# An expert's second block of rows is flipped and split in the middle of the first block's up product, and the gather into its buffer goes out ahead of the scatter

## The chip, the cores and the metric

The kernel runs on one core of one Trainium2 chip. The metric is the device time of one execution in microseconds (us). TensorE (PE in the rows, PEld for its weight loads) does matrix products and transposes, VectorE (DVE), ScalarE (ACT) and GpSimd (POOL) do elementwise work, SyncE (SP) starts most transfers. Each engine runs its own instructions in order; they meet through semaphores.

## The reference

One layer: a convolution branch and a pooling branch, a mixture of 64 experts over 1024 tokens, an embedding step, a norm. The change touches the expert part alone, which is this (each token goes to 8 of 64 experts; an expert's tokens are cut into blocks of 128 rows):

```python
def expert_block(acc, blk):
    tok, g, e = blk
    xb = xt[tok]
    hb = jax.nn.silu(xb @ w_e_gate[e]) * (xb @ w_e_up[e])
    yb = (hb @ w_e_down[e]) * g[:, None].astype(xb.dtype)
    return acc.at[tok].add(yb), None
```

`xt` is 1024 tokens by 1024, gate and up have 256 columns each, down is 256 by 1024. All is float32.

## The kernel before

A product in float32 is made of three: both operands are split into a rounded high part and a low rest, and high x high, high x low and low x high are summed in PSUM.

The expert stage is a loop over 32 pairs of experts, unrolled twice (`s` is 0 or 1), written out by hand for each engine. `plan_of` reads four numbers of the expert `e`: its first block `b`, its number of blocks `more` (1 or 2 in this data), how many further blocks came before (`behind`), and the first block two experts on (`ahead`). All first blocks use the row buffers `xg[0]` and `xg[1]` in turn; every further block uses `xg[2]`.

How the rows of one block come to TensorE: GpSimd gathers 128 rows into `xg` (L780). TensorE flips them with eight transposes into the PSUM bank X_T (`flip_rows`, L1044). ScalarE copies X_T rounded to `xh` (`round_rows`, L1322). VectorE subtracts `xh` from X_T to make `xl` (`split_rows`, L1686 and L1687). There is one X_T for all blocks, so a flip waits until the split of the flip before it is done (semaphore `x_split`).

TensorE's turn of expert `e`: flip the first block of expert e+1; first half of the up product of `e` (12 matmuls, L1056 to L1058; gate and up are one product 512 wide); flip the hidden rows of the block before (`flip_hidden`, L1050); second half of the up product; if there is a second block, flip its rows; down product of the block before (12 matmuls, L1069 to L1071). With a second block there follows: flip the hidden rows of the first block, the whole up product of the second (24 matmuls), the down product of the first.

Hidden rows: when an up product is done, ScalarE takes the sigmoid (L1330), VectorE makes `sgm` (L1696) and `hid` (L1699), TensorE flips `hid`, ScalarE rounds it (`hth`, L1326), VectorE splits it (`htl`, L1691), and the down product may run. Between these stand the rounding (ScalarE, L1338 `gu_hi`, L1342 `dn_hi`) and the splitting (VectorE, L1704 `gu_lo`, L1709 `dn_lo`) of the next weights, in pieces of 128x1024.

VectorE's turn of expert `e` before the change, in the order of its calls: `split_rows` of the next expert's first block, `split_hidden`, `split_up` pieces 0 and 1, `hide` (that is `sgm` and `hid`), `split_rows` of the second block if there is one, `split_up` pieces 2 and 3, two of `split_down`.

GpSimd's turn: once the next expert's first block is split, gather the first block of expert e+3. If `e` has one block and e+1 has two, gather the second block of e+1 now. Then scatter-add the finished rows. If `e` has two blocks, the next second block is gathered after that scatter.

Of the kernel before, what the change touches and what calls it, by code (L numbers as in the profile page):

```python
# [31 lines left out]
KC = D // P  # L32
# [25 lines left out]
def wait_at(eng, sem, value, gate):  # L58


    eng.wait_ge(sem, value)
    eng.sem_inc(gate, 1)
# [62 lines left out]
def build(nc, i, out):  # L125
# [314 lines left out]
    with ExitStack() as c:  # L440
# [31 lines left out]
        gu_rounded, gu_split = sem("gu_rounded"), sem("gu_split")  # L472
# [29 lines left out]
        def further(b, j):  # L502
            return nc.s_assert_within(b + j, 0, COLS - 2, skip_runtime_bounds_check_because=(
                "the experts' blocks are at most E + S * TOP_K / P together"))
# [142 lines left out]
        def _(pool):  # L647
# [127 lines left out]
            g = gates[2]  # L775
            def gather(q, b, count_sem, count):

                nc.gpsimd.tensor_copy(cur[q][:], table[:, bass.ds(b + 1, 1)]).then_inc(count_sem, 1)  # L778
                wait_at(pool, count_sem, count, g)
                nc.gpsimd.indirect_dma_start(xg[q][:], None, h2_d, bass.IndirectOffsetOnAxis(ap=cur[q][:], axis=0),  # L780
                                             bounds_check=S - 1, oob_is_err=False).then_inc(gathered[q], 16)
# [35 lines left out]
            with pool.Fori(0, E // 2) as r:  # L817
                for s in range(2):
                    e = r * 2 + s
                    b, more, behind, ahead = plan_of(pool, e)  # L820
                    next_more = plan_of(pool, e + 1)[1]
                    wait_at(pool, x_split, b + 2, g)
                    gather(1 - s, ahead, picked, e + 4)

                    with pool.If(more <= 1):
                        with pool.If(next_more > 1):
                            gather(2, further(b, 2), picked_x, behind + 1)

                    wait_at(pool, scattered[s], r * 16 + 16, g)
                    wait_at(pool, scattered[2], behind * 16 + 16, g)  # L830
                    scatter(s, s, b)
                    with pool.If(more > 1):
                        with pool.Fori(1, more) as j:
                            bj = further(b, j)
                            with pool.If(j < more - 1):
                                wait_at(pool, x_split, bj + 2, g)
                                gather(2, further(bj, 1), picked_x, behind + j + 1)
                            with pool.If(j >= more - 1):
                                with pool.If(next_more > 1):
                                    wait_at(pool, x_split, bj + 2, g)  # L840
                                    gather(2, further(bj, 2), picked_x, behind + j + 1)

                            wait_at(pool, scattered[1 - s], r * 16 + (16 * s + 16), g)
                            wait_at(pool, scattered[2], (behind + j) * 16, g)
                            scatter(1 - s, 2, bj)
# [12 lines left out]
        def _(pe):  # L858
# [183 lines left out]
            def flip_rows(q):  # L1042
                for k in range(KC):
                    last = nc.tensor.transpose(X_T[:, k * P:(k + 1) * P], xg[q][:, k * P:(k + 1) * P], ident[:])  # L1044
                last.then_inc(flipped, 1)
# [7 lines left out]
            def up(q, s, ks, last=None):  # L1053
                for k in ks:
                    x, w = slice(k * P, (k + 1) * P), slice(k * 2 * FF, (k + 1) * 2 * FF)
                    nc.tensor.matmul(G_P[q], xh[q][:, x], gh[s][:, w], start=(k == 0), stop=False)  # L1056
                    nc.tensor.matmul(G_P[q], xl[q][:, x], gh[s][:, w], start=False, stop=False)  # L1057
                    last = nc.tensor.matmul(G_P[q], xh[q][:, x], gl[s][:, w], start=False, stop=(k == KC - 1))  # L1058
                if k == KC - 1:
                    last.then_inc(upped, 1)  # L1060
# [22 lines left out]
            with pe.Fori(0, E // 2) as r:  # L1083
                for s in range(2):
                    e = r * 2 + s
                    b, more, behind, _ = plan_of(pe, e)
                    wait_at(pe, gathered[1 - s], (r + (1 + s)) * 16, g)
                    wait_at(pe, x_split, b + 1, g)
                    flip_rows(1 - s)
                    wait_at(pe, gu_split, r * 8 + (4 * s + 2), g)  # L1090
                    up(s, s, range(KC // 2))
                    flip_hidden(b)
                    wait_at(pe, gu_split, r * 8 + (4 * s + 4), g)
                    up(s, s, range(KC // 2, KC))
                    with pe.If(more > 1):
                        wait_at(pe, gathered[2], (behind + 1) * 16, g)
                        wait_at(pe, x_split, b + 2, g)
                        flip_rows(2)
                    wait_at(pe, dn_split, e * 2 + 2, g)
                    down(b, 1 - s)  # L1100
                    with pe.If(more > 1):
                        with pe.Fori(1, more) as j:
                            bj = further(b, j)
                            flip_hidden(bj)
                            wait_at(pe, x_split, bj + 2, g)
                            up(2, s, range(KC))
                            with pe.If(j < more - 1):
                                wait_at(pe, gathered[2], (behind + j + 1) * 16, g)
                                flip_rows(2)
                            wait_at(pe, dn_split, e * 2 + 4, g)  # L1110
                            down(bj, s)
# [70 lines left out]
        def _(act):  # L1182
# [168 lines left out]
            with act.Fori(0, E // 2) as r:  # L1351
                for s in range(2):
                    e = r * 2 + s
                    b, more, behind, _ = plan_of(act, e)

                    def round_next(ps):
                        for p in ps:
                            wait_at(act, gu_in[1 - s][p], (r + (1 + s)) * 16, g)
                            round_up(1 - s, p)

                    round_rows(1 - s, b)
                    wait_at(act, dn_in[s], r * 16 + 16, g)
                    for p in range(DOWN // PIECE):
                        round_down(s, p)
                    round_hidden(b)
                    round_next(range(2))
                    sigmoid(s, b)
                    with act.If(more > 1):
                        round_rows(2, b + 1)
                    round_next(range(2, PIECES))  # L1370
                    wait_at(act, scattered[s], r * 16 + 16, g)
                    read_y(s, b)
                    with act.If(more > 1):
                        with act.Fori(1, more) as j:
                            bj = further(b, j)
                            round_hidden(bj)
                            sigmoid(2, bj)
                            with act.If(j < more - 1):
                                round_rows(2, bj + 1)
                            wait_at(act, scattered[2], (behind + j) * 16, g)  # L1380
                            read_y(2, bj)
# [77 lines left out]
        def _(dve):  # L1459
# [263 lines left out]
            with dve.Fori(0, E // 2) as r:  # L1723
                for s in range(2):
                    e = r * 2 + s
                    b, more, _, _ = plan_of(dve, e)
                    split_rows(1 - s, b, e + 1)
                    split_hidden(b)
                    for p in range(2):
                        split_up(1 - s, p, r * 8 + (4 * s + 5 + p))  # L1730
                    hide(s, b)
                    with dve.If(more > 1):
                        split_rows(2, b + 1, e)
                    for p in range(2, 4):
                        split_up(1 - s, p, r * 8 + (4 * s + 5 + p))
                    for p in range(DOWN // PIECE):
                        split_down(s, p, e * 2 + (p + 1))
                    with dve.If(more > 1):
                        with dve.Fori(1, more) as j:
                            bj = further(b, j)  # L1740
                            split_hidden(bj)
                            hide(2, bj)
                            with dve.If(j < more - 1):
                                split_rows(2, bj + 1, e)
# [114 lines left out]
```

## Time and profile before

| what | value |
|---|---|
| median of three runs | 1973.97 us (1973.53 to 1982.3) |
| time of the profiled execution | 1975.51 us |
| its span | 1973.8 us |
| TensorE matmul busy | 1836.1 us, 93% |
| VectorE busy | 1328.9 us, 67% |
| mean granted clock of TensorE | 0.973 |

The span runs from the first to the last instruction of one profiled execution; the time has 1.7 us more around it. The expert loop takes from about 830 to 1780 us. Busy times are unions of an engine's instructions. A row of a timeline gives the start in us, the duration in us, engine, line, operation, the tile written and the tiles read, and in brackets the idle time of the engine just before with what ended it.

### The profile page before, as it was taken

Reading aid. Unit: us, or ns where it says so; the run is one execution under the profiler, and the core shown is the slowest. Engines: PE = TensorE matmul, PEld = TensorE weight load, DVE = VectorE, ACT = ScalarE, POOL = GpSimd, SP = SyncE. Lnnn points to the kernel's source line nnn. Section 1 sums busy time; section 2 is a strip of 40 time slices with the busy share of each in tenths; the row PEclk is TensorE's granted clock in tenths of the full one; section 3 lists DMA queues with packets and bytes.
Section 4 is the critical chain, followed back from the end, with each engine's and each line's share of the span. In section 5 each row is a group of like instructions: output and inputs, shape, how many; then the busy total and the mean of one; then the engine's idle time right before and its main releaser. Section 6 shows DMA issues by size and latency. Waiting matters only on the chain.

```text
span 1973.8 us, 32560 instructions
## 1 busy us (share of the span) xinstructions
PE 1836.1 (93%) x8372; PEld 1488.6 (75%) x8373; DVE 1328.9 (67%) x1552; ACT 859.7 (44%) x1044; POOL 864.5 (44%) x683
## 2 busy tenths in 40 slices
PE   4999999989899998899999999989999999998886
PEld 2888888868788766777878788877878777876765
DVE  6199999833864258776666767676586768664343
ACT  4101010124401122265656766676576666665434
POOL 3457677754565584344443433344334434341000
PEclk8999999999999999899999999999999999999888
DMA  3531112221333212698878999998799989875231
GB/s 111 176 138 43 53 43 85 96 90 65 113 133 112 96 36 99 257 324 301 265 225 272 331 289 302 289 313 264 226 304 297 310 277 302 268 215 175 79 128 43
DMA packets 114246, 372.29 MB, mean 189 GB/s; under 512 B 23968, under 2 KB 33312, under 8 KB 106016
## 3 DMA queue, kind: packets, MB, share of 16 engines
q1 hardware_dynamic: 83296, 293.88, 41.4%
q0 software_dynamic: 28608, 69.55, 15.6%
q10 hardware_dynamic: 2304, 8.39, 1.1%
q8 instruction: 20, 0.33, 0.1%
q14 instruction: 18, 0.15, 0.0%
HBM read 327.65 MB, written 82.10 MB: 208 GB/s over the span
## 4 chain that ended last, share of the span: by engine, by line
PE 60%; DVE 11%; issue 9%; ACT 9%; DMA 4%; ACTq 2%; POOL 2%; DVEq 0%; POOLq 0%; SPq 0%
PE bank L119 10%; PE bank L120 10%; PE bank L121 10%; PE bank L1056 5%; PE bank L1058 5%; PE bank L1057 5%; PE bank L1069 3%; PE bank L1071 3%; PE bank L1070 3%; ACT gu_hi L1338 3%; DVE xl L1687 2%; DMA xg<-h_rows,cur 2%; DMA dn_raw<-in_w_dn 2%; ACTq L498 2%; ACT dn_hi L1342 2%
## 5 line engine op out<-in xcount | busy, mean ns | idle before, releaser
L119 PE MATMUL bank<-x_hi,w_hi 128*128 128x512 f32 x832 | 331.4, 398 | 23.3 <-DVE x_lo L185 15.6
L788 POOL DMA_INDIRECT acc_rows<-y,cur x98 | 187.2, 1910 | 351.7 <-ACT y L1334 330.7
L1056 PE MATMUL bank<-gu_hi,xh 128*128 128x512 f32 x776 | 316.2, 407 | 15.4 <-DVE xl L1687 15.2
L120 PE MATMUL bank<-x_lo,w_hi 128*128 128x512 f32 x832 | 327.7, 394 | 0.0
L121 PE MATMUL bank<-x_hi,w_lo 128*128 128x512 f32 x832 | 327.3, 393 | 0.0
L1704 DVE TENSOR_TENSOR gu_lo<-gu_raw,gu_hi 128x1024 fp32r<-128x1024 f32 x260 | 306.7, 1220 | 22.8 <-ACT gu_hi L1338 21.5
L1058 PE MATMUL bank<-gu_lo,xh 128*128 128x512 f32 x776 | 303.9, 392 | 0.0
L1057 PE MATMUL bank<-gu_hi,xl 128*128 128x512 f32 x776 | 303.2, 391 | 0.0
L1475 DVE SCALAR_TENSOR_TENSOR bank<-a_buf,c_w_dw,bank 128x1024 f32<-128x1024 f32 x232 | 276.8, 1278 | 0.0
L1338 ACT CAST gu_hi<-gu_raw 128x1024 fp32r<-128x1024 f32 x260 | 259.9, 1053 | 0.0
L119 PEld LDWEIGHTS bank<-x_hi,w_hi 128*128 128x128 f32 x832 | 158.7, 191 | 61.2 <-issue 20.2
L120 PEld LDWEIGHTS bank<-x_lo,w_hi 128*128 128x128 f32 x832 | 158.6, 191 | 33.7 <-issue 1.2
L121 PEld LDWEIGHTS bank<-x_hi,w_lo 128*128 128x128 f32 x832 | 158.5, 190 | 33.4
L1056 PEld LDWEIGHTS bank<-gu_hi,xh 128*128 128x128 f32 x776 | 145.8, 188 | 46.4 <-issue 21.0
L283 POOL TENSOR_SCALAR w_hi<-w_raw 128x1024 fp32r<-128x1024 f32 x60 | 65.3, 1088 | 258.6 <-PE bank L121 241.2
L1058 PEld LDWEIGHTS bank<-gu_lo,xh 128*128 128x128 f32 x776 | 145.6, 188 | 31.4
L780 POOL DMA_INDIRECT xg<-h_rows,cur x100 | 128.3, 1283 | 90.7 <-POOL cur L778 83.1
L1057 PEld LDWEIGHTS bank<-gu_hi,xl 128*128 128x128 f32 x776 | 146.3, 188 | 25.8
L1069 PE MATMUL bank<-dn_hi,hth 128*128 128x512 f32 x392 | 157.6, 402 | 6.5 <-DVE htl L1691 6.3
L1071 PE MATMUL bank<-dn_lo,hth 128*128 128x512 f32 x392 | 154.7, 395 | 0.0
L1070 PE MATMUL bank<-dn_hi,htl 128*128 128x512 f32 x392 | 154.1, 393 | 0.0
L1709 DVE TENSOR_TENSOR dn_lo<-dn_raw,dn_hi 128x1024 fp32r<-128x1024 f32 x128 | 150.8, 1218 | 0.0
(279 smaller groups left out, 3043.1 us busy)
## 6 DMA issues: line engine op xcount, KB each, us to landing
gu_raw<-in_w_gu SPq DMA_DIRECT2D x256, 512.0 KB, 5.7
dn_raw<-in_w_dn SPq DMA_DIRECT2D x64, 1024.0 KB, 8.3
w_raw<-in_w_mix SPq DMA_DIRECT2D x60, 512.0 KB, 3.5
acc_rows<-zeros SPq DMA_DIRECT2D x18, 512.0 KB, 5.7
acc_t<-acc_rows SPq DMA_DIRECT2D x16, 512.0 KB, 5.7
res<-in_x SPq DMA_DIRECT2D x8, 512.0 KB, 7.2
ga_d<-stage ACTq DMA_DIRECT2D x8, 512.0 KB, 2.6
gb_d<-stage ACTq DMA_DIRECT2D x8, 512.0 KB, 2.6
```

What stands on the lines that cost most here:

```text
L119: nc.tensor.matmul(o, wh[:, cols], x_hi[:, k, t], start=(i == 0), stop=False)
L120: nc.tensor.matmul(o, wh[:, cols], x_lo[:, k, t], start=False, stop=False)
L121: last = nc.tensor.matmul(o, wl[:, cols], x_hi[:, k, t], start=False, stop=(i == len(ks) - 1))
L1056: nc.tensor.matmul(G_P[q], xh[q][:, x], gh[s][:, w], start=(k == 0), stop=False)
L1057: nc.tensor.matmul(G_P[q], xl[q][:, x], gh[s][:, w], start=False, stop=False)
L1058: last = nc.tensor.matmul(G_P[q], xh[q][:, x], gl[s][:, w], start=False, stop=(k == KC - 1))
L1069: nc.tensor.matmul(o, hth[:, x], dh[s][:, w], start=(f == 0), stop=False)
L1070: nc.tensor.matmul(o, htl[:, x], dh[s][:, w], start=False, stop=False)
L1071: last = nc.tensor.matmul(o, hth[:, x], dl[s][:, w], start=False, stop=(f == 1))
L1338: nc.scalar.copy(gh[s][:, w], rg[s][:, w]).then_inc(gu_rounded, 1)
L1475: nc.vector.scalar_tensor_tensor(out=dst, in0=src, scalar=w, in1=slots[2 + s], op0=ALU.mult, op1=ALU.add).then_inc(tap, 1)
L1704: nc.vector.tensor_tensor(gl[s][:, w], rg[s][:, w], gh[s][:, w], ALU.subtract).then_inc(gu_split, 1)
```

## The change

The flip, the rounding and the splitting of the second block's rows move ahead. On TensorE the flip stands between the two halves of the first block's up product, where it stood between that product and the down product. On ScalarE the rounding stands before the first two pieces of the next weights, on VectorE the split before the first two pieces and before `hide`. On GpSimd, in an expert with two blocks, the gather of the next second block is issued as soon as the second block's rows are split, ahead of the first block's scatter.

```diff
+                    with pool.If(more > 1):
+                        wait_at(pool, x_split, b + 3, g)
+                        with pool.If(more > 2):
+                            gather(2, further(b, 2), picked_x, behind + 2)
+                        with pool.If(more <= 2):
+                            with pool.If(next_more > 1):
+                                gather(2, further(b, 3), picked_x, behind + 2)
 
                     wait_at(pool, scattered[s], r * 16 + 16, g)
                     wait_at(pool, scattered[2], behind * 16 + 16, g)
...
-                            with pool.If(j >= more - 1):
-                                with pool.If(next_more > 1):
-                                    wait_at(pool, x_split, bj + 2, g)
-                                    gather(2, further(bj, 2), picked_x, behind + j + 1)
...
                     flip_hidden(b)
-                    wait_at(pe, gu_split, r * 8 + (4 * s + 4), g)
-                    up(s, s, range(KC // 2, KC))
                     with pe.If(more > 1):
                         wait_at(pe, gathered[2], (behind + 1) * 16, g)
                         wait_at(pe, x_split, b + 2, g)
                         flip_rows(2)
+                    wait_at(pe, gu_split, r * 8 + (4 * s + 4), g)
+                    up(s, s, range(KC // 2, KC))
                     wait_at(pe, dn_split, e * 2 + 2, g)
                     down(b, 1 - s)
...
                     round_hidden(b)
+                    with act.If(more > 1):
+                        round_rows(2, b + 1)
                     round_next(range(2))
                     sigmoid(s, b)
-                    with act.If(more > 1):
-                        round_rows(2, b + 1)
                     round_next(range(2, PIECES))
...
                     split_hidden(b)
+                    with dve.If(more > 1):
+                        split_rows(2, b + 1, e)
                     for p in range(2):
                         split_up(1 - s, p, r * 8 + (4 * s + 5 + p))
                     hide(s, b)
-                    with dve.If(more > 1):
-                        split_rows(2, b + 1, e)
```

Below is TensorE's order around the end of the first block's up product, before the change (`xg_440` holds the second block's rows; L61 is a wait).

```order
L1056 MATMUL bank<-gu_hi_415,xh_425 128x512
L1057 MATMUL bank<-gu_hi_415,xl_428 128x512
L1058 MATMUL bank<-gu_lo_417,xh_425 128x512
L1095 COMPARE_AND_BRANCH
L61 ISA
L61 REGISTER_ALU
L1044 MATMUL bank<-ident,xg_440 128x128 x8
L1095 UNCONDITIONAL_BRANCH
L61 ISA
L61 REGISTER_ALU
L1069 MATMUL bank<-dn_hi_422,hth 128x512
```

The same engine after the change, in the middle of that up product (all lines of the changed file from here on are 7 higher).

```order
L1063 MATMUL bank<-gu_hi_415,xh_425 128x512
L1064 MATMUL bank<-gu_hi_415,xl_428 128x512
L1065 MATMUL bank<-gu_lo_417,xh_425 128x512
L1057 MATMUL bank<-ident,hid 128x128 x2
L1100 COMPARE_AND_BRANCH
L61 ISA
L61 REGISTER_ALU
L1051 MATMUL bank<-ident,xg_440 128x128 x8
L1100 UNCONDITIONAL_BRANCH
L61 REGISTER_ALU
L1063 MATMUL bank<-gu_hi_415,xh_425 128x512
L1064 MATMUL bank<-gu_hi_415,xl_428 128x512
```

The eight transposes and the waits ahead of them now stand directly behind the flip of the hidden rows, and twelve matmuls later in the old order stand behind them.

VectorE's order in the same turn before the change, from the split of the hidden rows on (`gate_443` and `xl_430` are the second block's).

```order
L1691 TENSOR_TENSOR htl<-bank,hth 128x256
L61 ISA
L1704 TENSOR_TENSOR gu_lo_418<-gu_raw_414,gu_hi_416 128x1024
L61 REGISTER_ALU
L1704 TENSOR_TENSOR gu_lo_418<-gu_raw_414,gu_hi_416 128x1024
L1696 SCALAR_TENSOR_TENSOR sgm<-bank,gate_441,sgm 128x256
L1699 TENSOR_TENSOR hid<-bank,sgm 128x256
L1732 COMPARE_AND_BRANCH
L61 REGISTER_ALU
L1686 ISA
L1686 COPY gate_443<-xg_440 128x1
L1687 TENSOR_TENSOR xl_430<-bank,xh_427 128x1024
```

And after it.

```order
L1736 COMPARE_AND_BRANCH
L61 REGISTER_ALU
L1693 ISA
L1693 COPY gate_443<-xg_440 128x1
L1694 TENSOR_TENSOR xl_430<-bank,xh_427 128x1024
L1736 UNCONDITIONAL_BRANCH
L61 ISA
L1711 TENSOR_TENSOR gu_lo_418<-gu_raw_414,gu_hi_416 128x1024
L61 REGISTER_ALU
L1711 TENSOR_TENSOR gu_lo_418<-gu_raw_414,gu_hi_416 128x1024
L1703 SCALAR_TENSOR_TENSOR sgm<-bank,gate_441,sgm 128x256
L1706 TENSOR_TENSOR hid<-bank,sgm 128x256
```

The split of the second block's rows, which stood behind `sgm` and `hid`, stands ahead of the two weight pieces and of both.

## Rows read from the trace of the kernel before

**Rows 1.** The page: its head, and TensorE's group of high-part up matmuls (count behind x).

```profile
span 1973.8 us, 32560 instructions
...
L1056 PE MATMUL bank<-gu_hi,xh 128*128 128x512 f32 x776 | 316.2, 407 | 15.4 <-DVE xl L1687 15.2
```

**Rows 2.** Window: length; busy PE, PEld, DVE, ACT, POOL; granted clock; DMA share, GB/s.

```profile
880.00:1780.00 900.00, 864.60 (x4197) 708.16 (x4196) 638.21 (x813) 571.86 (x719) 363.41 (x364) 1.00 0.89 282
```

**Rows 3.** TensorE's waits in the expert loop: total, times, longest in us.

```profile
PE bank L1056 <- DVE xl L1687: 15.2, 25, 0.8
PE bank L1044 <- DMA xg<-h_rows,cur: 12.1, 7, 2.8
PE bank L1069 <- DVE htl L1691: 6.3, 6, 2.5
```

**Rows 4.** Timeline of TensorE: an expert with two blocks, after one with one.

```profile
1186.17 1.03 PE L1044 MATMUL bank<-ident,xg 128*128 128x128 f32 x8
...
1189.78 0.38 PE L1050 MATMUL bank<-ident,hid 128*128 128x128 f32 x2
...
1192.75 1.03 PE L1044 MATMUL bank<-ident,xg 128*128 128x128 f32 x8
...
1197.45 0.47 PE L1056 MATMUL bank<-gu_hi,xh 128*128 128x512 f32 x1 [0.67 <-DVE xl L1687]
...
1205.73 1.03 PE L1044 MATMUL bank<-ident,xg 128*128 128x128 f32 x8
...
1215.04 1.03 PE L1044 MATMUL bank<-ident,xg 128*128 128x128 f32 x8
```

**Rows 5.** Timeline of VectorE and ScalarE in the same turn.

```profile
1191.09 1.21 DVE L1687 TENSOR_TENSOR xl<-bank,xh 128x1024 fp32r<-128x1024 f32 x1
...
1192.72 2.36 DVE L1704 TENSOR_TENSOR gu_lo<-gu_raw,gu_hi 128x1024 fp32r<-128x1024 f32 x2
...
1193.91 1.02 ACT L1322 CAST xh<-bank 128x1024 fp32r<-128x1024 f32 x1
...
1195.00 0.48 DVE L1696 SCALAR_TENSOR_TENSOR sgm<-bank,gate,sgm 128x256 f32<-128x256 f32 x1
...
1195.62 0.42 DVE L1699 TENSOR_TENSOR hid<-bank,sgm 128x256 f32<-128x256 f32 x1
...
1196.09 1.22 DVE L1687 TENSOR_TENSOR xl<-bank,xh 128x1024 fp32r<-128x1024 f32 x1
1197.22 2.35 DVE L1704 TENSOR_TENSOR gu_lo<-gu_raw,gu_hi 128x1024 fp32r<-128x1024 f32 x2
```

**Rows 6.** Timeline of an expert with two blocks that follows one with two.

```profile
1406.95 1.02 ACT L1322 CAST xh<-bank 128x1024 fp32r<-128x1024 f32 x1 [0.98 <-issue]
...
1408.29 1.21 DVE L1687 TENSOR_TENSOR xl<-bank,xh 128x1024 fp32r<-128x1024 f32 x1
...
1408.30 0.38 PE L1050 MATMUL bank<-ident,hid 128*128 128x128 f32 x2
...
1411.27 1.03 PE L1044 MATMUL bank<-ident,xg 128*128 128x128 f32 x8
...
1415.95 0.47 PE L1056 MATMUL bank<-gu_hi,xh 128*128 128x512 f32 x1 [0.66 <-DVE xl L1687]
```

**Rows 7.** Timeline around two second-block flips that wait for their gather.

```profile
1101.33 0.38 PE L1050 MATMUL bank<-ident,hid 128*128 128x128 f32 x2
...
1107.00 1.06 PE L1044 MATMUL bank<-ident,xg 128*128 128x128 f32 x8 [2.52 <-DMA xg<-h_rows,cur]
...
1110.67 0.38 PE L1050 MATMUL bank<-ident,hid 128*128 128x128 f32 x2
...
1610.00 1.50 PE L1044 MATMUL bank<-ident,xg 128*128 128x128 f32 x8 [2.77 <-DMA xg<-h_rows,cur]
```

**Rows 8.** Busy time by stretch behind TensorE's waits of 2.52 and 2.77 us (columns as in 2).

```profile
1107.00:1112.00 5.00, 5.00 (x27) 4.24 (x28) 4.49 (x7) 3.82 (x5) 1.35 (x3) 1.00 1.05 323
...
1610.00:1613.00 3.00, 3.00 (x12) 2.63 (x13) 0.89 (x4) 1.38 (x2) 1.07 (x2) 0.58 1.03 295
```

More of the change, by code:

```diff
@@ L835, in _ @@
                             with pool.If(j < more - 1):
-                                wait_at(pool, x_split, bj + 2, g)
-                                gather(2, further(bj, 1), picked_x, behind + j + 1)
-                            with pool.If(j >= more - 1):
-                                with pool.If(next_more > 1):
-                                    wait_at(pool, x_split, bj + 2, g)
-                                    gather(2, further(bj, 2), picked_x, behind + j + 1)
+                                wait_at(pool, x_split, bj + 3, g)
+                                with pool.If(j < more - 2):
+                                    gather(2, further(bj, 2), picked_x, behind + j + 2)
+                                with pool.If(j >= more - 2):
+                                    with pool.If(next_more > 1):
+                                        gather(2, further(bj, 3), picked_x, behind + j + 2)
                             wait_at(pool, scattered[1 - s], r * 16 + (16 * s + 16), g)
```

## The prediction

> **What bounds the kernel now.** I read the page first, then busy time by stretch, then TensorE's waits in the expert loop, then the timeline of single turns. The page counts 776 high-part up matmuls [rows 1]; a block has eight, so there are 97 blocks for 64 experts, and 33 experts have a second block. In the loop TensorE is busy for 864.6 of 900 us at a granted clock of 1.00, that is at its 2.4 GHz level [rows 2]. No other engine is near that, so the loop lasts as long as TensorE's own work plus its waits. Those are few [rows 3]: 25 waits (15.2 us) of the second block's up product for `xl`, and 7 (12.1 us) of a flip for its gathered rows. These two are what the change can remove. The third row, 6.3 us, belongs to late down weights, which it does not touch.
>
> The cost of a wait is a little more than its idle time, since the matmul pipeline drains. A turn with one block takes 1215.04 - 1205.73 = 9.31 us, the turn with two before it 1205.73 - 1186.17 = 19.56 [rows 4]. Two blocks without a wait would be 18.62, so the idle 0.67 cost 0.94 us. In all, the removable waits are worth 25 x 0.94 + 12.1, some 36 us.
>
> **What the change moves, and what it runs into.** The same rows show why the flip of the second block stood so late. X_T is one bank. The flip may start only when VectorE has split the next expert's first block out of it. In the turn of rows 4 and 5 that split, the first `xl`, runs from 1191.09 to 1192.30; the flip came at 1192.75, just behind it, covered by the second half of the up product. In the new order TensorE arrives at this flip when the flip of the hidden rows is done, at 1189.78 + 0.38 = 1190.16. It then stands for 2.3 us with twelve matmuls queued behind the waiting transposes that need nothing but weights long since split. Where a turn with two blocks follows another such turn, VectorE is less behind: the first `xl` ends at 1408.29 + 1.21 = 1409.50 and TensorE arrives at 1408.68 [rows 6], a wait of 0.8 us. I went through all 33 turns this way. 19 follow a turn with one block, where `xl` ends 0.9 to 2.6 us after TensorE's arrival; 13 follow one with two (0.5 to 0.85); only the loop's first turn has it done in time.
>
> The second cost is VectorE's order. The split of the second block now stands ahead of two weight pieces and of `sgm` and `hid`, and the flip of `hid` is what TensorE wants next after the down product. I lay the new turn out from T, the start of the second block's flip, with durations from the old one:
>
> - flip 1.03, and ScalarE's `xh` starts 0.13 behind it (1193.91 after 1192.75 + 1.03) [rows 4, 5]: T + 1.16.
> - an idle VectorE starts `xl` 1.34 after `xh` started (1406.95, 1408.29) [rows 6]: T + 2.50. It is idle there, for the pieces queued behind need ScalarE's `gu_hi`, which is now behind `xh` too.
> - the next weight piece 1.13 later (1196.09, 1197.22), two of them 2.28 (1192.72 to 1195.00), `sgm` to `hid` 0.62, `hid` 0.42 [rows 5]: T + 6.95.
> - TensorE resumes 0.14 after VectorE's end (1197.45 against 1196.09 + 1.22) [rows 4, 5]: the flip of `hid` starts at T + 7.09, the second block's up product about 0.14 later, at T + 7.2.
>
> TensorE by itself would be there sooner. From the old flip to the first matmul of the second block's product is 1197.45 - 1192.75 = 4.70 with its wait of 0.94 in it [rows 4], so 3.76 without, and the half product that now stands behind the flip adds 2.8 (from the flip of the hidden rows at 1189.78 to the old flip at 1192.75 are 2.97 us, less 0.14 for the hidden flip's own share). That makes T + 6.6, so `hid` is late by about 0.6 us. The wait on `xl` is gone, and a wait on `hid` stands in its place.
>
> **The sum, by kind of turn** (start of the second block's product, new against old):
>
> - after a turn with one block, gather in time, 12 turns: T = 1192.30 + 0.14 = 1192.44, product at 1199.65 against 1197.45: 2.2 us later each, 26.4 us.
> - after a turn with two, 13 turns: T = 1409.64, product at 1416.85 against 1415.95: 0.9 each, 11.7 us.
> - after a turn with one block, gather late, 7 turns. All seven waits for gathered rows are of this kind, the first at 1107.00, the seventh at 1650.17. The gather is issued in the turn before, in code that is not moved, so the rows land when they did and T stays 1107.00. The old product started at about 1110.67 + 0.14 = 1110.81 [rows 7], the new one at 1114.2: 3.4 each. The waiting flip now has 2.8 us less work in front of it. One of the seven also waited for down weights and has 0.5 to lose: 6 x 3.4 + 0.5 = 20.9 us.
> - the loop's first turn: nothing.
>
> That is 59.0 us, with the removed waits already in it. The gather that is issued ahead of the scatter serves the 13 turns after a turn with two blocks. None of the seven waits is of that kind, so it is worth nothing; nor does it cost, for the scatter behind it waits for the down product's copy, which comes later still. Its price without that cover is the issue, about 2 us a turn on GpSimd alone.
>
> **The clock.** Behind the wait of 2.77 us the granted clock was 0.58 over 3 us, which is the 1.2 GHz level for most of it, and the flip took 1.50 instead of 1.03; behind 2.52 us it stayed 1.00 [rows 7, 8]. In the seven late turns TensorE will now stand from 1101.33 + 0.38 to 1107.00, 5.3 us, and no less than 3.4 in the others. I take it that these lose the clock: 0.47 us on the flip, and about half of what twelve slower matmuls add, since the wait on `hid` absorbs 0.6: some 1.1 each, 7 us. The twelve waits of 2.3 us lie below both rows and I count no loss.
>
> The Trainium skill (TensorE: Matmul & The Clock Gate, Part 1: The HAM clock gate) says that the throttled state is the default one and that activity releases it. By that rule alone every longer wait would be followed by slow matmuls, which is rival C; the trace agrees for 2.77 us and not for 2.52.
>
> Together 66 us on the profiled execution's 1975.51. That one lies 1.5 us above the median of 1973.97, so the forecast for the median is 1974 + 66 = 2040 us.
>
> **Rivals.**
>
> - B, only the wait on X_T is new. If ScalarE and VectorE run closer than the old rows and `hid` comes as early as TensorE, 32 x 0.6 = 19 us fall away: 2021. For it: `hid` is not among the large waits of the old loop [rows 3]. Against: another 1.3 us of VectorE's work now stand ahead of it.
> - C, the clock falls behind all 19 longer waits: 12 x 1.1 = 13 us more, 2053, and up to 2065 if the wait on `hid` hides none of it.
> - D, faster: X_T is free when TensorE comes, the flip hides, and the removable 36 us go: 1938. It decides at the end of the first `xl`: that must come 2.1 us earlier in the 19 turns and 0.8 in the 13. For it only that VectorE is idle for a third of the loop; against it that this idle time lies in the second halves of turns with two blocks, and nothing ahead of the first `xl` is changed.
> - E, gains and losses cancel: 1964 to 1984. It would need VectorE to be half as far behind as the rows show.
>
> **Chances.** The forecast 0.62, B 0.12, C 0.14, D 0.07, E 0.05. The range for eight in ten, 2012 to 2066, covers B, the forecast and C; what lies below it is D and E. A run of three tells a change of about 0.5% (10 us) from none: faster 0.07, same 0.05, slower 0.88.
>
> **What would show it.** In the changed profile TensorE's waits should have flips of `xg` waiting for `xl` some 20 times or more with 2.3 and 1 us each, flips waiting for the gather six or seven times with 3.5 to 5.5 us, flips of `hid` waiting some 30 times with about 0.5 us, and no up product waiting for `xl`. Turns with two blocks should be 20.5 us after a turn with two and 21.8 after a turn with one. Turns with one block should stay at 9.31 to 9.9. The prediction is wrong if VectorE's first `xl` starts before TensorE's flip of the hidden rows in turns that follow one block.

## The result, and the profile after

The changed kernel took 2052.91 us in the median of four runs (2045.21 to 2056.72), against 1975.56 for the kernel before in the same comparison: a ratio of 1.038, 95% interval 1.034 to 1.042. The profiled execution took 2052.72 us, its span is 2051.1.

First TensorE's waits in the expert loop, the view of [rows 3], now of the changed kernel (total us, times, longest; all lines of the loop are 7 higher here).

```profile
PE bank L1051 <- DMA xg<-h_rows,cur: 50.5, 12, 5.4
PE bank L1051 <- DVE xl L1694: 26.8, 20, 2.6
PE bank L1057 <- DVE hid L1706: 6.6, 12, 0.6
PE bank L1057 <- issue: 4.1, 7, 0.7
```

The 25 waits of the up product for `xl` are gone. In their place flips (L1051) wait for `xl`, 20 times, and for gathered rows, 12 times instead of 7 and for 50.5 us instead of 12.1; the flip of the hidden rows (L1057) waits for `hid`. The waits put down to "issue" in the last row are of the same flip, in the same place of other turns. Every one of the 33 turns with two blocks now has a wait in front of its second flip (20, 12, and one of 0.2 us in the loop's first turn, put down to "issue") but none in front of the second block's product.

One turn after a turn with one block, TensorE's transposes only, as in [rows 4]:

```profile
1143.01 1.03 PE L1051 MATMUL bank<-ident,xg 128*128 128x128 f32 x8
...
1146.63 0.38 PE L1057 MATMUL bank<-ident,hid 128*128 128x128 f32 x2
...
1149.19 1.06 PE L1051 MATMUL bank<-ident,xg 128*128 128x128 f32 x8 [2.19 <-DVE xl L1694]
...
1156.30 0.41 PE L1057 MATMUL bank<-ident,hid 128*128 128x128 f32 x2 [0.56 <-DVE hid L1706]
...
1164.81 1.03 PE L1051 MATMUL bank<-ident,xg 128*128 128x128 f32 x8
```

VectorE in that turn, the view of [rows 5]:

```profile
1145.47 2.38 DVE L1716 TENSOR_TENSOR dn_lo<-dn_raw,dn_hi 128x1024 fp32r<-128x1024 f32 x2
1147.78 0.14 DVE L1693 COPY gate<-xg 128x1 f32 x1
1147.84 1.21 DVE L1694 TENSOR_TENSOR xl<-bank,xh 128x1024 fp32r<-128x1024 f32 x1
1148.97 0.41 DVE L1698 TENSOR_TENSOR htl<-bank,hth 128x256 fp32r<-128x256 f32 x1
1151.63 0.15 DVE L1693 COPY gate<-xg 128x1 f32 x1 [2.25 <-ACT xh L1329]
1151.70 1.22 DVE L1694 TENSOR_TENSOR xl<-bank,xh 128x1024 fp32r<-128x1024 f32 x1
1152.83 2.35 DVE L1711 TENSOR_TENSOR gu_lo<-gu_raw,gu_hi 128x1024 fp32r<-128x1024 f32 x2
1155.10 0.48 DVE L1703 SCALAR_TENSOR_TENSOR sgm<-bank,gate,sgm 128x256 f32<-128x256 f32 x1
1155.73 0.42 DVE L1706 TENSOR_TENSOR hid<-bank,sgm 128x256 f32<-128x256 f32 x1
```

TensorE comes to the second flip at 1147.01. VectorE is still busy with the `dn_lo` pieces of the turn with one block until 1147.85 and frees X_T at 1149.05; the flip starts 0.14 later. Then VectorE stands idle for 2.25 us until ScalarE has rounded the new rows, and works without a pause to `hid`, which ends at 1156.15. From the flip to the flip of `hid` are 1156.30 - 1149.19 = 7.11 us. The turn lasts 21.80, where the like turn before lasted 19.56 [rows 4].

A turn after a turn with two blocks ([rows 6]), and one whose gather is late ([rows 7]):

```profile
1445.98 1.03 PE L1051 MATMUL bank<-ident,xg 128*128 128x128 f32 x8
...
1450.94 1.06 PE L1051 MATMUL bank<-ident,xg 128*128 128x128 f32 x8 [0.93 <-DVE xl L1694]
...
1458.05 0.41 PE L1057 MATMUL bank<-ident,hid 128*128 128x128 f32 x2 [0.56 <-DVE hid L1706]
...
1466.62 1.03 PE L1051 MATMUL bank<-ident,xg 128*128 128x128 f32 x8
...
1408.14 1.94 PE L1051 MATMUL bank<-ident,xg 128*128 128x128 f32 x8 [5.10 <-DMA xg<-h_rows,cur]
1417.23 0.38 PE L1057 MATMUL bank<-ident,hid 128*128 128x128 f32 x2
```

The first has 0.93 in front of the flip and 0.56 in front of `hid`, 20.64 us in all. In the second the flip takes 1.94 instead of 1.03, and the flip of `hid` comes 9.09 after it, without a wait in its brackets: now TensorE itself is late. The view by stretch shows why (columns: window: length; busy PE, PEld, DVE, ACT, POOL; granted clock; DMA share, GB/s).

```profile
1149.20:1156.30 7.10, 6.54 (x33) 5.25 (x33) 4.70 (x8) 5.52 (x7) 1.44 (x3) 1.00 0.83 288
1408.10:1411.10 3.00, 2.96 (x11) 2.76 (x12) 0.00 (x0) 0.90 (x1) 0.12 (x1) 0.50 0.76 277
1411.10:1414.10 3.00, 3.00 (x9) 2.32 (x8) 2.65 (x4) 2.01 (x3) 0.62 (x1) 0.53 0.08 31
1414.10:1417.20 3.10, 3.10 (x15) 2.53 (x14) 2.53 (x4) 2.27 (x3) 1.32 (x2) 1.00 0.60 181
```

Behind the wait of 2.19 us the clock stayed at 1.00. Behind 5.10 us it was at half, the 1.2 GHz level, for most of six microseconds. Of all 33 turns, 14 had a granted clock below 1.00 (0.68 to 0.83) between the second flip and the flip of `hid`; all 14 follow a turn with one block.

### The profile page after: what moved, and what is told of

It is laid out like the page before. It is cut to its first block, busy times and chain, and to the rows that moved or that the text cites. A ratio compares the mean times of both kernels' runs of the same rounds, so it can differ in the third digit from the quotient of the medians.

```text
span 2051.1 us, 32697 instructions
## 1 busy us (share of the span) xinstructions
PE 1859.1 (91%) x8372; PEld 1506.3 (73%) x8373; DVE 1325.5 (65%) x1552; ACT 864.5 (42%) x1044; POOL 859.4 (42%) x683
## 4 chain that ended last, share of the span: by engine, by line
PE 58%; DVE 11%; issue 9%; ACT 8%; DMA 5%; POOL 2%; ACTq 2%; DVEq 1%; POOLq 1%; SPq 0%
PE bank L119 9%; PE bank L121 9%; PE bank L120 9%; PE bank L1063 5%; PE bank L1064 4%; PE bank L1065 4%; DMA xg<-h_rows,cur 4%; ACT gu_hi L1345 3%; PE bank L1078 2%; PE bank L1076 2%; PE bank L1077 2%; PE bank L1051 2%; DVE xl L1694 1%; ACTq L498 1%; DVE lane_id L1667 1%
## 5 line engine op out<-in xcount | busy, mean ns | idle before, releaser
L788 POOL DMA_INDIRECT acc_rows<-y,cur x98 | 175.6, 1792 | 358.4 <-ACT y L1341 319.5
L1063 PE MATMUL bank<-gu_hi,xh 128*128 128x512 f32 x776 | 323.9, 417 | 0.0
L1065 PE MATMUL bank<-gu_lo,xh 128*128 128x512 f32 x776 | 309.5, 399 | 0.0
L1064 PE MATMUL bank<-gu_hi,xl 128*128 128x512 f32 x776 | 309.3, 399 | 0.0
L1051 PE MATMUL bank<-ident,xg 128*128 128x128 f32 x784 | 111.6, 289 | 77.6 <-DMA xg<-h_rows,cur 50.5
L1063 PEld LDWEIGHTS bank<-gu_hi,xh 128*128 128x128 f32 x776 | 151.2, 195 | 28.3 <-issue 0.2
L1064 PEld LDWEIGHTS bank<-gu_hi,xl 128*128 128x128 f32 x776 | 150.7, 194 | 26.9
L1051 PEld LDWEIGHTS bank<-ident,xg 128*128 128x128 f32 x784 | 95.6, 149 | 93.8 <-issue 86.2
L780 POOL DMA_INDIRECT xg<-h_rows,cur x100 | 123.6, 1236 | 91.5 <-POOL cur L778 88.3
L1693 DVE COPY gate<-xg 128x1 f32 x97 | 14.7, 151 | 223.7 <-ACT xh L1329 185.1
```

The lines of the kernel that those rows point to most:

```text
L788: nc.gpsimd.indirect_dma_start(acc_d[a], bass.IndirectOffsetOnAxis(ap=cur[3 + q][:], axis=0), y[q][:], None, bounds_check=S - 1, oob_is_er ...
```

## The experiments

Ten kernels. The theory: the one bank X_T makes the early flip wait for the first split, and from the flip a chain through ScalarE and VectorE takes 7.1 us to `hid`. The rivals: the gather ahead of the scatter is what costs (or helps); VectorE's order alone is what costs; the clock.

**1. GpSimd's part alone** (the first hunk and the loop's hunk of the change, on the kernel before).

> The kernel before with GpSimd's part of the change alone: in a turn with two blocks the gather goes out ahead of the scatter, all flips and splits stay where they were. Theory (one X_T bank and the chain behind it): none of the seven waits for gathered rows is in a turn that this gather serves, so 0 to -1 us against before. Rival (the gather ahead of the scatter is what costs, by pushing the scatter back or by crowding the transfers): 20 us or more slower. Rival (the gather is the useful part): about 12 us faster.

Measured: 1978.32 us, ratio 1.0005 (0.9994 to 1.0016). TensorE waits 7 times, 12.9 us, for gathered rows, as before. On the kernel before, the gather ahead of the scatter does nothing, as the theory has it; both rivals on it fall.

**2. The change without GpSimd's part.**

> The changed kernel with GpSimd's part taken back. Theory: the gather behind the scatter still lands before the next turn's flip (scatter about 7 us after the flip's start, gather 2 us later, landing 6.6 after that, wanted 19 us after), so within 10 us of the changed kernel's 2053. Rival (the earlier flip needs the earlier gather): the 13 turns that follow a turn with two blocks wait 2 us or more for their rows, 2080 or more.

Measured: 2059.72, ratio 1.042 (1.040 to 1.044). The total is within the theory's range, 7 us above the changed kernel, a difference that the two intervals do not separate. The turns show more. Of the 13 flips after a turn with two blocks, eight now wait 1.2 to 1.9 us for gathered rows, where none did in the changed kernel, and by their lengths these 13 turns cost 20.8 us instead of 13.9. So the rows did not all land before the flip, as the expectation had it, and in these turns the earlier gather saves some 7 us once the flip stands early. The rival wanted 27 us or more in all.

**3. TensorE's part alone** (flip moved, with GpSimd's part; ScalarE's and VectorE's order as before).

> The changed kernel with ScalarE's and VectorE's order as before: only TensorE's flip (and the gather) are moved. Theory: the wait for X_T alone carries the loss; the second block's product starts about 7.4 us after the flip, limited by its own xl again, so 2045 to 2065 us, with waits of a flip for xl as in the changed kernel and waits of the product for xl back. Rival (VectorE's new order, hid behind the second split, carries a good part): 2035 or less.

Measured: 2045.16, ratio 1.033 (1.031 to 1.036).

```profile
PE bank L1051 <- DVE xl L1694: 38.0, 25, 2.6
PE bank L1051 <- DMA xg<-h_rows,cur: 32.0, 7, 5.5
...
PE bank L1063 <- DVE xl L1694: 8.7, 32, 0.3
```

The moved flip brings nearly the whole loss without VectorE's new order: 69 of 77 us, with what its waits cost in clock. Waits of the product for `xl` are back, but with 0.28 each in place of 0.67 [rows 4]: the half product puts 2.8 us more work behind the flip, while `xl` ends 6.9 us after the flip where it was 4.6 before the change. So VectorE's and ScalarE's move gains nothing on top of TensorE's. The intervals of the two totals overlap. By the turns the move costs a little: one behind a turn with two blocks lasts 20.62 in the changed kernel and 20.32 here.

**4. ScalarE's and VectorE's part alone** (TensorE's flip where it was).

> The changed kernel with TensorE's order as before: ScalarE's rounding and VectorE's split stand ahead, the flip does not. Theory: hid comes 7.1 us after the flip's start wherever the flip stands, TensorE is there after 3.7, so each turn with two blocks loses 2.5 us (3.4 where the gather is late), 2060 to 2085 us, with waits of 3.4 us for hid and none of a flip for xl. Rival (only the X_T wait costs): near 1975.

Measured: 2118.57, ratio 1.072 (1.069 to 1.074): slower than the change itself, and above the range.

```profile
1174.72 1.03 PE L1051 MATMUL bank<-ident,xg 128*128 128x128 f32 x8
...
1181.80 0.41 PE L1057 MATMUL bank<-ident,hid 128*128 128x128 f32 x2 [3.27 <-DVE hid L1706]
```

7.08 us from the flip to the flip of `hid` again, with TensorE ready after 3.8 of them. The chain's length does not depend on the flip's place, which was the point. In the change the early flip hides most of it: the wait on `hid` is 0.56 there and 3.27 here. The mechanism gives turns of 22.2 us, and three such turns are there. But more than half of the turns after a wait of 3.27 us last 23.8. Two turns from the second flip to their ends, one of either kind, with the columns of the view by stretch above:

```profile
1174.72:1190.34 15.62, 12.35 (x60) 9.96 (x59) 10.15 (x13) 6.74 (x9) 4.72 (x4) 1.00 0.87 262
1206.23:1223.45 17.22, 13.95 (x59) 11.10 (x58) 10.15 (x13) 6.74 (x9) 4.72 (x4) 0.90 0.89 274
```

The granted clock of this stretch was below 1.00 in 29 of the 33 turns, and 0.949 over the whole run. I had not counted that. At 1.6 us a turn (23.8 against 22.2) it is 46 us, more than the 34 by which the time lies above the range.

**5. An earlier gather on the kernel before.** In turns with one block:

```diff
-                    wait_at(pool, x_split, b + 2, g)
-                    gather(1 - s, ahead, picked, e + 4)
-
                     with pool.If(more <= 1):
                         with pool.If(next_more > 1):
                             gather(2, further(b, 2), picked_x, behind + 1)
+                    wait_at(pool, x_split, b + 2, g)
+                    gather(1 - s, ahead, picked, e + 4)
```

> The kernel before, with one edit: in a turn with one block, the gather of the next expert's second block is issued ahead of the gather of the first block two experts on, and ahead of the wait for the first split, since its buffer has long been free. Theory: the seven late gathers land 2 us or more earlier and their waits (12.1 us, and the 1.6 us lost to the clock behind the longest) go: 12 to 15 us faster than before, 1961. Rival (the transfers are crowded and the rows land when they did): no change.

Measured: 1971.08, ratio 0.9967 (0.9955 to 0.9980): 6.4 us faster, half of what I expected.

```profile
PE bank L1056 <- DVE xl L1687: 20.4, 32, 0.8
```

No flip waits for gathered rows any more, but the product's waits for `xl` went from 25 to 32. The seven late turns had hidden that wait behind the late gather; with the gather in time it shows. Two waits in series on one engine are not worth their sum.

**6. The same earlier gather on the changed kernel.**

> The changed kernel with the same hoisted gather. Theory: flips no longer wait for the gather (12 waits, 50.5 us), but they still wait for X_T, 2.2 us in each turn that follows one block; the 12 shrink to that and some clock comes back: 2015 to 2032. Rival (late gathers are the whole loss in those turns): near 1990.

Measured: 2023.74, ratio 1.023 (1.021 to 1.025). The turn that waited 5.10 us for its gather, in this kernel:

```profile
1392.99 1.03 PE L1051 MATMUL bank<-ident,xg 128*128 128x128 f32 x8
...
1399.17 1.06 PE L1051 MATMUL bank<-ident,xg 128*128 128x128 f32 x8 [2.19 <-DVE xl L1694]
...
1406.27 0.41 PE L1057 MATMUL bank<-ident,hid 128*128 128x128 f32 x2 [0.55 <-issue]
...
1414.77 1.03 PE L1051 MATMUL bank<-ident,xg 128*128 128x128 f32 x8
```

It waits for X_T instead, and lasts 21.78 like the others. 46 us of the changed kernel's 77 stay, so the late gathers, clock included, were some 31.

**7. A second bank.** On top of 6, the second block is flipped into the bank of the down product, which is free at that point; the down product then waits for the second split.

```diff
+    X_Q = [slots[0], slots[0], slots[2]]
...
-                        wait_at(pe, x_split, b + 2, g)
+                        wait_at(pe, y_read, b + 1, g)
                         flip_rows(2)
                     wait_at(pe, gu_split, r * 8 + (4 * s + 4), g)
                     up(s, s, range(KC // 2, KC))
+                    with pe.If(more > 1):
+                        wait_at(pe, x_split, b + 3, g)
```

(`flip_rows`, `round_rows` and `split_rows` use `X_Q[q]` in place of X_T.)

> The changed kernel with the hoisted gather, and the second block flipped into the PSUM bank of the down product (free at that point) in place of X_T; the down product then waits for the second split. Theory: with neither the gather nor the one bank to wait for, a turn with two blocks is 0.3 us longer than before, and the late gathers' 14 us are won: 1965 to 1985, no flip waiting for xl. Rival (VectorE's order, hid 7.1 us behind the flip, is what costs): 2010 or more.

Measured: 1985.51, ratio 1.004 (1.003 to 1.006), just above the range. This one edit, against experiment 6, took away 38 us. The flip starts 1192.55, directly behind the flip of the hidden rows, and the wait moves to the down product:

```profile
1192.33 0.38 PE L1058 MATMUL bank<-ident,hid 128*128 128x128 f32 x2
...
1192.55 1.04 PE L1052 MATMUL bank<-ident,xg 128*128 128x128 f32 x8
...
1197.40 0.47 PE L1077 MATMUL bank<-dn_hi,hth 128*128 128x512 f32 x1 [1.04 <-DVE xl L1697]
```

So the wait on the one bank, clock included, was most of what was left of the loss: six turns of experiment 6 had a granted clock of 0.79 between the second flip and the flip of `hid`, here one was below 1.00 (0.86). Four flips wait for their rows again, 5.1 us together, since they now start 3.8 us into the turn instead of 6.2. It also shows that the early flip wins nothing even with a bank of its own: VectorE's split then comes 1.0 us late for the down product, where it came 0.67 late for the up product before. With the same gather the old order is 14 us faster (experiment 5).

**8. The clock.** In the changed kernel, sixteen transposes of the identity that nobody reads, ahead of the waiting flip, in turns with two blocks.

```diff
                     with pe.If(more > 1):
+                        for _ in range(16):
+                            nc.tensor.transpose(G_P[1 - s][:, 0:P], ident[:], ident[:])
                         wait_at(pe, gathered[2], (behind + 1) * 16, g)
```

> The changed kernel with sixteen transposes of the identity (their result is read by nobody) between the flip of the hidden rows and the waiting flip, in turns with two blocks: 1.9 us of work where TensorE stood still. Theory with the clock as a part of the loss: the waits left are 0.3 us after one block and 3.4 where the gather is late, the turns at 22.5 us and more that had no late gather return to 21.8, the late ones fall from 24 to 26.6 to about 24, while the 13 turns after two blocks grow by 0.6; granted clock above the changed kernel's 0.960; total 2035 to 2055. Rival (those turns are long for another reason): they keep their length, total 2060 or more.

Measured: 2054.98, ratio 1.039 (1.037 to 1.041); the profiled spans and mean clocks of the changed kernel and of this one:

```profile
core 0: 2051.1 us, clock 0.960
```

```profile
core 0: 2054.8 us, clock 0.971
```

The turn that lasted 22.53 in the changed kernel is at 21.79 here, with a wait of 0.45 left, as forecast. Five of the late ones still wait 2.7 to 4.0 us behind the extra work and stay at 24.8 to 27.3. These five alone have a granted clock below 1.00 between the second flip and the flip of `hid`, where the changed kernel has 14 such turns; what the slow turns take beyond 7.11 us there fell from 15.0 to 6.7. Turns after one block, with the loop's first turn, lost 60.6 us against before instead of 68.6; the 13 others paid 9 us for the extra transposes. So the clock is a part of the loss; 8 us came back by either count, and the trade is even.

**9 and 10. Removing the old wait for `xl` where it arose.** TensorE's and ScalarE's orders are those of before, the gather that of 5; only VectorE's order in turns with two blocks is changed. First the two weight pieces moved behind `hide` and the second split:

```diff
-                    for p in range(2):
-                        split_up(1 - s, p, r * 8 + (4 * s + 5 + p))
+                    with dve.If(more <= 1):
+                        for p in range(2):
+                            split_up(1 - s, p, r * 8 + (4 * s + 5 + p))
                     hide(s, b)
                     with dve.If(more > 1):
                         split_rows(2, b + 1, e)
+                        for p in range(2):
+                            split_up(1 - s, p, r * 8 + (4 * s + 5 + p))
```

> The kernel before with the hoisted gather and, in turns with two blocks alone, VectorE's first two weight pieces behind hide and the second split in place of ahead of them. TensorE's order is that of before. Theory: sgm and hid follow the sigmoid at once, xl starts 2.5 us after the flip, the second block's product finds it ready: the 25 waits of 0.94 us go with the late gathers, 1935 to 1945. Rival (the weights, split later, hold back the next loads): waits of the up product for gu_lo or of ScalarE for the weights appear, 1960 or more.

Measured: 2005.24, ratio 1.014 (1.012 to 1.016): a miss of 65 us.

```profile
PE bank L1069 <- DVE htl L1691: 60.7, 37, 2.9
...
PE bank L1056 <- DVE xl L1687: 2.6, 4, 0.8
```

The waits for `xl` did go, to 4. But `htl` of the first block stood behind four `gu_lo` and two `dn_lo` pieces and made the extra down product wait 1.6 us in 32 of the 33 turns with two blocks (1.0 in the other). I had not followed VectorE's queue past the second split. The rival named the wrong consumer. So the last kernel puts one `dn_lo` piece into VectorE's idle time ahead of `sgm` and `htl` ahead of the rest:

```diff
...
+                    with dve.If(more > 1):
+                        split_down(s, 0, e * 2 + 1)
+                        hide(s, b)
+                        split_rows(2, b + 1, e)
+                        for p in range(2):
+                            split_up(1 - s, p, r * 8 + (4 * s + 5 + p))
+                        split_hidden(further(b, 1))
+                        split_down(s, 1, e * 2 + 2)
+                        for p in range(2, 4):
+                            split_up(1 - s, p, r * 8 + (4 * s + 5 + p))
...
```

> The kernel before with the hoisted gather and VectorE's order changed in turns with two blocks alone: one dn_lo piece, sgm and hid, the second split, two gu_lo pieces, htl of the first block, the other dn_lo piece, two gu_lo pieces. TensorE's, ScalarE's orders are those of before. Theory: neither xl nor htl is late any more, the 32 waits of 0.94 us go and none takes their place: 1971 - 30 = 1941, turns with two blocks at 18.6 to 18.9. Rival (VectorE's work between the second split and the extra down product is too much in any order): waits for htl or gu_lo of 0.5 us or more, 1960 or more.

Measured: 1945.69, ratio 0.9836 (0.9822 to 0.9849), faster than both kernels and 5 us above the sum in the expectation. A turn with two blocks:

```profile
1176.96 1.03 PE L1044 MATMUL bank<-ident,xg 128*128 128x128 f32 x8
...
1180.58 0.38 PE L1050 MATMUL bank<-ident,hid 128*128 128x128 f32 x2
...
1183.55 1.03 PE L1044 MATMUL bank<-ident,xg 128*128 128x128 f32 x8
...
1187.20 0.38 PE L1050 MATMUL bank<-ident,hid 128*128 128x128 f32 x2
...
1195.66 1.03 PE L1044 MATMUL bank<-ident,xg 128*128 128x128 f32 x8
```

It lasts 18.70 us, against 18.62 for two blocks without any wait. Four waits for `xl` are left in the loop (2.6 us), each in a turn in which a down product waited as well, or right behind such a turn.

## Why the prediction came out right

The forecast was 2040 in 2012 to 2066, the time 2052.91. Step by step:

- **The wait on X_T.** Right in place and size: 2.3 us forecast behind one block and 0.8 to 1.0 behind two, 2.19 and 0.93 measured in the rows above. Experiments 3, 6 and 7 show it as the main loss: the flip alone loses 69 us, and with the gather in time a bank of its own gives 38 back.
- **The chain to `hid`.** T + 7.09 forecast, 7.11 measured (7.08 in experiment 4). The wait of 0.6 on `hid` is there as 0.56. Rival B is out. But "The second cost is VectorE's order" claims too much: with VectorE's old order (experiment 3) the product waits for `xl` instead, and the total is only 8 us less, with intervals that overlap.
- **The gather ahead of the scatter is worth nothing.** Right on the kernel before (experiment 1) and wrong behind the early flip, where it is worth about 7 us in the 13 turns that it serves (experiment 2). The sum did not suffer, since the change has that gather in it.
- **The kinds of turn.** By the lengths of all turns the 13 behind two blocks lost 13.9 us (forecast 11.7), the 19 behind one block and the first turn 68.6 (forecast 47.3 and 7 for the clock); turns with one block behind another gave 3.3 back, not forecast.
- **Mis-sized: late gathers.** Twelve flips waited for gathered rows, not seven. GpSimd issued them at the same point as before: the one of the 5.10 us wait 3.58 us ahead of the end of the hidden flip in both kernels. The flip that waited for it started about 0.8 us later, counted from the issue. The changed kernel with only TensorE's part (experiment 3) again has seven. What lengthens the transfer stays open. By the starts of the twelve flips, against the old landing or the end of `xl`, it is some 7 us.
- **Mis-sized: the clock.** I counted seven losses of about 1 us. Taking 7.11 us as the undisturbed way from the flip to the flip of `hid`, 14 turns took 0.8 to 2.0 longer, 15 us together. They are the 14 whose granted clock was below 1.00 on that way; in the 19 others it was 1.00. One of them had lost 1.6 us to the clock before the change already ([rows 7, 8], the flip at 1610.00), so 13 us are new. The price of 1.1 each was right; the count was not. That I counted none for the twelve waits of 2.3 us was the mistake: besides the seven late turns of the forecast, seven of those twelve lost it, the five whose gather came late after all and two with waits of 2.2 us.

These two, 7 and 6 us beyond the forecast, with 2 more from the 13 turns, 1 from the loop's first turn and 3.3 given back by the turns with one block, are the 13 us by which the loop lost more than forecast (79 instead of 66); in the medians it is 77 instead of 66. Rival C was half right: the clock fell behind seven of the twelve waits, not all. That its 2053 meets the measured time is luck: it has 13 us of clock for all twelve, and nothing for the later gathers. With extra work in the gap (experiment 8) the mean granted clock rose from 0.960 to 0.971. That agrees with the rule of the Trainium skill (TensorE: Matmul & The Clock Gate, Part 1: The HAM clock gate) that activity releases the throttle.

## What to carry to other kernels

Before work is moved ahead on the busiest engine, look up who must free what it writes to, and when; here the flip already stood as early as the one bank allowed, and twelve matmuls that covered the wait were put behind it. Follow the other engine's queue to the end of the turn, not to the first instruction that is served: the same wait was moved to `hid`, to the down product and to `htl` before an order was found that moved it nowhere. And a wait in series with another is worth only what the other does not cover.

## What the runs showed of the hardware

The granted clock after a wait is not a matter of its length alone. Two flips of the changed kernel waited nearly the same time for `xl`; the one at 1149.19 took 1.06 us behind 2.19, this one 1.94:

```profile
1482.19 1.94 PE L1051 MATMUL bank<-ident,xg 128*128 128x128 f32 x8 [2.23 <-DVE xl L1694]
...
1482.19:1490.17 7.98, 7.98 (x33) 6.66 (x33) 4.62 (x8) 5.18 (x6) 1.45 (x3) 0.79 0.85 310
```

The second line is the view by stretch from that flip to the flip of `hid`: the granted clock was 0.79, where it was 1.00 behind the flip at 1149.19.

And in experiment 4, waits of one length, 3.27 us, were followed by turns of 22.2 and of 23.8 us, at granted clocks of 1.00 and 0.90. In the changed kernel all twelve waits of 2.9 us and more were followed by a granted clock below 1.00, and two of the seven of 2.2 to 2.6 after a turn with one block; what the 14 cost is 1.1 us each in the mean. In experiment 2 one wait of 3.45 us lost none. A price for such a wait can be given as a mean over many, not for one.
